# The other order of steps between the eighth tile and the experts, with turns of the identity matrix on TensorE, in an encoder block with a mixture of experts

## The diff under test

- In TensorE's list the turns and the router of the last sample tiles come before the prompt's merges 2 to 4, and merges 3 and 4 after the turn of the affinities.
- Three subtractions for the prompt's low parts (two of weights, one of `m_low`) go from VectorE to GpSimd; the low part of piece 3 goes there too, with a semaphore of its own (`s_plow`).
- VectorE takes the prompt's products between the first five rounds of the search, and scales tile 9 after it has copied the turned columns, not before.
- The first expert's rows are taken up (`x_rows`, `x_high`, `x_low`) before pieces 2 and 3; `gate_up(0, 0)` waits for the first half of them only. The waits for the stores stand behind that.
- For block 1, pieces are split ahead of the waits for the prompt's products, all four `gate_up(1, ...)` run before `gate_up_prompt(0)`, and `gate_up_prompt(1)` follows `turn_hidden(0)`.
- `keep_busy(n)` turns the identity matrix n times into a bank that nobody reads: 36 times ahead of the wait for the found tokens, 12 times after each of `turn(8)` and `turn(9)`.

```diff
--- before.py
+++ after.py
@@ -1600,6 +1600,7 @@
     s_ht, s_hth, s_htl, s_htp = again("ht"), again("hth"), again("htl"), again("htp")
     s_xt, s_xev, s_xh, s_xl = again("xt"), again("xev"), again("xh"), again("xl")
     s_rows, s_rows_first = again("erows"), again("erows_first")
+    s_plow = again("plow")
     s_oact, s_odve, s_oprompt = again("oact"), again("odve"), again("oprompt")
     s_eadd, s_stored, s_last = again("eadd"), again("stored"), again("last")
 
@@ -1608,6 +1609,10 @@
     xin = [t.x_prompt[0], t.x_sample[0]]
     first_d = {b: k for k, (kind, b, i) in enumerate(PIECES_W) if kind == "d" and i == 0}
     first_gu = {b: k for k, (kind, b, i) in enumerate(PIECES_W) if kind == "gu" and i == 0}
+    def piece_split(k):
+
+        return (s_plow, 1) if k == 3 else (s_low, k + 1 if k < 3 else k)
+
     def x_round(b):
 
         return b // FB_N + 1, b % FB_N - 1
@@ -1742,7 +1747,6 @@
         sp.dma_start(gate2[:], t.gates_dram[1].unsqueeze(0).to_broadcast([P, 2, D])).then_inc(s_last, 16)
         for k in range(RAW, NPW):
             kind, b, i = PIECES_W[k - RAW]
-            sp.wait_ge(s_low, k - RAW + 1)
             sp.wait_ge(s_pg if kind == "gu" else s_pd, b + 1)
             load_piece(sp, t, k)
         sp.wait_ge(s_pg, NBLK)
@@ -1788,13 +1792,27 @@
         for tl in range(NS_T - 1):
             residual(tl)
         residual(NS_T - 1)
+        def prompt_weights_low(n):
+            pool.wait_ge(s["wphigh"], n + 1)
+            pool.wait_ge(s["wplow"], n)
+            pool.tensor_tensor(wp_low[n % NWP], wp_raw[n % NWP], wp_high[n % NWP], ALU.subtract).then_inc(s["wplow"], 1)
+
+        def prompt_low(h):
+            pool.wait_ge(s["ph"], h + 1)
+            pool.tensor_tensor(m_low[:, :, 4 * h:4 * h + 4], mergedP[:, 4 * h:4 * h + 4].rearrange("p c (x n) -> p x c n", x=2),
+                               m_high[:, :, 4 * h:4 * h + 4], ALU.subtract)
+            pool.drain()
+            pool.sem_inc(s["pl"], 1)
+
         for n in range(KC):
             prompt_merge(n)
-        pool.wait_ge(s["ph"], 2)
-        pool.tensor_tensor(m_low[:, :, 4:KC], mergedP[:, 4:KC].rearrange("p c (x n) -> p x c n", x=2), m_high[:, :, 4:KC],
-                           ALU.subtract)
-        pool.drain()
-        pool.sem_inc(s["pl"], 1)
+            if n == 3:
+                prompt_weights_low(6)
+            if n == 4:
+                prompt_weights_low(7)
+            if n == 5:
+                prompt_low(0)
+        prompt_low(1)
         pool.wait_ge(s["rows"], 64)
         pool.wait_ge(s["mc"], 1)
         pool.tensor_tensor(row[:], row[:], bias[:], ALU.add)
@@ -1825,6 +1843,8 @@
         gather(rows_s, t.idx_s, 0, s_rows_first, t.xn_dram[0:NSAMPLE])
         for k in range(2):
             pool.wait_ge(s_nd[k], 16 * len(range(k, NT, 2)))
+        pool.wait_ge(s_high, 4)
+        pool.tensor_tensor(w_low[3][:], t.ring[:, 3], w_high[3][:], ALU.subtract).then_inc(s_plow, 1)
         pool.wait_ge(s["idxp"], 1)
         gather(rows_p, t.idx_p, 0, s_rows)
         pool.wait_ge(s["idxq"], 1)
@@ -1936,17 +1956,17 @@
         prompt_merge(1)
         turn(NS_T - 2)
         route(NS_T - 3)
-        prompt_merge(2)
         turn(NS_T - 1)
         route(NS_T - 2)
-        prompt_merge(3)
         route(NS_T - 1)
-        prompt_merge(4)
+        prompt_merge(2)
         pe.wait_ge(s["aff"], 1)
         pe.wait_ge(s["mc"], 1)
         for k in range(QT):
             mm = pe.transpose(ps_aff[0:2 * NE, k * P:(k + 1) * P], lg_s[:, k].rearrange("p h e -> p (h e)"), t.ident[:])
         mm.then_inc(s["at"], 1)
+        prompt_merge(3)
+        prompt_merge(4)
         prompt_merge(5)
         prompt_merge(6)
         prompt_merge(7)
@@ -1960,6 +1980,13 @@
         pe.wait_ge(s["pp"], KC)
         out_part(NS_T + 1, 0)
         out_part(NS_T + 1, 1).then_inc(s["o"], 1)
+        def keep_busy(n):
+
+            for _ in range(n):
+                pe.transpose(bank[2][:, 0:P], t.ident[:], t.ident[:])
+
+        pe.wait_ge(s["scaled"], NS_T + 1)
+        keep_busy(36)
         pe.wait_ge(s["f"], 1)
         pe.transpose(ps_is[:, 0:2 * NE], best_s[:], t.ident[0:2 * NE, 0:2 * NE])
         pe.transpose(ps_is[:, 2 * NE:4 * NE], foundf_s[:], t.ident[0:2 * NE, 0:2 * NE]).then_inc(s["it"], 1)
@@ -1970,8 +1997,10 @@
         mm.then_inc(s["ib"], 1)
         pe.wait_ge(s["cleared"], 1)
         turn(NS_T)
+        keep_busy(12)
         route(NS_T)
         turn(NS_T + 1)
+        keep_busy(12)
 
         def turn_x(e, r):
 
@@ -1996,10 +2025,12 @@
             e = b // FB_N
             k0 = first_gu[b] + i
             if i == 0:
-                pe.wait_ge(s_xl, 2 * (e + 1))
+                pe.wait_ge(s_xl, 2 * e + 1 if e == 0 else 2 * (e + 1))
                 if b >= 1:
                     pe.wait_ge(s_hid, b)
-            pe.wait_ge(s_low, k0 + 1)
+            if b == 0 and i == 2:
+                pe.wait_ge(s_xl, 2)
+            pe.wait_ge(*piece_split(k0))
             wh, wl = w_high[k0 % SPLIT], w_low[k0 % SPLIT]
             for k in range(2):
                 c = 2 * i + k
@@ -2037,7 +2068,7 @@
 
         def down_prompt(b):
             pe.wait_ge(s_htp, b + 1)
-            pe.wait_ge(s_low, first_d[b] + 2)
+            pe.wait_ge(*piece_split(first_d[b] + 1))
             if b % FB_N == 0 and b >= FB_N:
                 pe.wait_ge(s_oprompt, b // FB_N)
             for k in range(4):
@@ -2070,28 +2101,37 @@
         turn_x(0, 0)
         route(NS_T + 1)
         turn_x(0, 1)
+        gate_up(0, 0)
         pe.wait_ge(s["affp"], 1)
         for k in range(2):
             mm = pe.transpose(ps_ip[0:NE, k * P:(k + 1) * P], lg_p[:, k], t.ident[:])
         mm.then_inc(s["atp"], 1)
-        gate_up(0, 0)
         gate_up(0, 1)
         gate_up(0, 2)
+        gate_up(0, 3)
         pe.wait_ge(s["fp"], 1)
         pe.transpose(ps_ip[0:CP, 256:256 + NE], best_p[:], t.ident[0:NE, 0:NE])
         pe.transpose(ps_ip[0:CP, 256 + NE:256 + 2 * NE], foundf_p[:], t.ident[0:NE, 0:NE]).then_inc(s["itp"], 1)
-        gate_up(0, 3)
         pe.wait_ge(s["icolsp"], 1)
         for k in range(2):
             mm = pe.matmul(ps_ip[:, 384 + k * NE:384 + (k + 1) * NE], four_ident[:], cols_p[:, k], start=True, stop=True)
         mm.then_inc(s["ibp"], 1)
-        for b in range(1, NBLK + 1):
+        gate_up(1, 0)
+        gate_up(1, 1)
+        gate_up(1, 2)
+        turn_x(0, 2)
+        gate_up(1, 3)
+        gate_up_prompt(0)
+        turn_hidden(0)
+        turn_x(1, 0)
+        gate_up_prompt(1)
+        down_prompt(0)
+        down(0, 0)
+        down(0, 1)
+        for b in range(2, NBLK + 1):
             if b < NBLK:
                 gate_up(b, 0)
                 gate_up(b, 1)
-            if b == 1:
-                turn_x(0, 2)
-                gate_up_prompt(0)
             turn_hidden(b - 1)
             if has_x(b):
                 turn_x(*x_round(b))
@@ -2279,13 +2319,13 @@
         norm(NS_T + 1)
         piece_high(2)
         modulate(NS_T + 1)
+        x_high(0, 0)
+        act.wait_ge(s["smp"], 1)
+        act.activation(lg_p[:], lg_p[:], ACT.Exp).then_inc(s["expp"], 1)
+        x_high(0, 1)
         for k in range(3):
             act.wait_ge(s_x1d[k], 16 * len(range(k, NT, 3)))
         piece_high(3)
-        act.wait_ge(s["smp"], 1)
-        act.activation(lg_p[:], lg_p[:], ACT.Exp).then_inc(s["expp"], 1)
-        x_high(0, 0)
-        x_high(0, 1)
         for b in range(NBLK + 1):
             if b >= 1:
                 piece_high(first_d[b - 1])
@@ -2295,19 +2335,24 @@
                 x_high(*x_round(b))
             if b + 1 < NBLK:
                 piece_high(first_gu[b + 1])
+            if b == 0:
+                piece_high(first_gu[1] + 1)
+                piece_high(first_gu[1] + 2)
             if b < NBLK:
                 act.wait_ge(s_used, first_gu[b] + 4)
                 act.activation(silu_s[:], ps_g[:], ACT.Silu).then_inc(s_silu, 1)
-            if b + 1 < NBLK:
+            if 1 <= b and b + 1 < NBLK:
                 piece_high(first_gu[b + 1] + 1)
+            if b == 0:
+                piece_high(first_gu[1] + 3)
             if b < NBLK:
                 act.wait_ge(s_pg, b + 1)
                 act.activation(silu_p[:], ps_p[:, 0:P], ACT.Silu).then_inc(s_silup, 1)
-            if b + 1 < NBLK:
+            if 1 <= b and b + 1 < NBLK:
                 piece_high(first_gu[b + 1] + 2)
             if b >= 1 and b % FB_N == 0:
                 give(b // FB_N - 1)
-            if b + 1 < NBLK:
+            if 1 <= b and b + 1 < NBLK:
                 piece_high(first_gu[b + 1] + 3)
 
     def vector(dve):
@@ -2449,34 +2494,22 @@
         prompt_parts(1)
         variance(1, NS_T - 1)
         modulate(NS_T - 2)
-        prompt_parts(2)
+        modulate(NS_T - 1)
         prompt_weights_low(4)
-        modulate(NS_T - 1)
-        prompt_parts(3)
         prompt_weights_low(5)
         dve.wait_ge(s["l"], NS_T)
         centre(lg_s[:].rearrange("p k h e -> p h k e"),
```

(58 more changed lines are left out.)

## The program it belongs to

```python
def expert_choice_ffn(h, w_router, w_gate, w_up, w_down):
    ...
    cap = CAPACITY_FACTOR * n_tok // N_EXPERTS          # 128 for sample, 32 for prompt
    aff = jax.nn.softmax((t @ w_router).astype(jnp.float32), axis=-1)
    gate, idx = lax.top_k(aff.T, cap)
    xe = t[idx]
    a = jnp.einsum('ecd,edf->ecf', xe, w_gate)
    u = jnp.einsum('ecd,edf->ecf', xe, w_up)
    ye = jnp.einsum('ecf,efd->ecd', jax.nn.silu(a) * u, w_down)
    ...

def encoder_layer(...):
    ...
    merged = jax.nn.sigmoid(za) * (y_ret @ w_br_ret) + jax.nn.sigmoid(zb) * (y_hg @ w_br_hg)
    x = x + ga1 * rms_norm(merged @ w_out, g_post1)
    h2 = rms_norm(x, g_pre2) * (1.0 + sc2) + sh2
    x = x + ga2 * rms_norm(expert_choice_ffn(h2, w_router, w_gate, w_up, w_down), g_post2)
    return x
```

## Baseline

| | |
|---|---|
| time, median of 3 | 2814.94 us (2814.88 to 2815.8) |
| profiled execution: its own time, span | 2815.09 us, 2813.4 us |
| TensorE (PE) busy | 2661.0 us, 95% |
| VectorE (DVE) busy | 1783.1 us, 63% |
| ScalarE (ACT) busy | 1343.2 us, 48% |
| GpSimd (POOL) busy | 285.5 us, 10% |
| mean granted TensorE clock | 0.977 of full speed |

### One profiled run, no edit

One profiled execution on the slowest core, in us unless ns is written; L12 is line 12 of the kernel. 1 busy time (PEld: TensorE's weight loads), 2 busy tenths in 40 slices (PEclk: granted clock), 3 DMA queues, 4 the chain that ended last, 5 costly groups with the idle time before them and its releaser, 6 DMA issues. The chain is left out here.

```text
span 2813.4 us, 48439 instructions
## 1 busy us (share of the span) xinstructions
PE 2661.0 (95%) x20554; PEld 2143.2 (76%) x20554; DVE 1783.1 (63%) x2142; ACT 1343.2 (48%) x1425; POOL 285.5 (10%) x264
## 2 busy tenths in 40 slices
PE   5999999999999999977999999999999999999993
PEld 3798888888888877875777777777777777777772
DVE  4575766757512045575777777777777777777775
ACT  5543535445322112534555555555555555555553
POOL 2010010100000022120010101011010101010001
PEclk8999999999999999987999999999999999999997
DMA  9211111110142265554888888888888888888886
GB/s 355 77 32 45 31 34 50 31 45 24 40 168 85 77 218 186 193 191 165 287 295 287 296 288 295 292 292 294 297 286 283 284 289 295 284 294 294 284 293 233
DMA packets 295096, 569.00 MB, mean 202 GB/s; under 512 B 24849, under 2 KB 100449, under 8 KB 294625
## 3 DMA queue, kind: packets, MB, share of 16 engines
q1 hardware_dynamic: 281984, 541.65, 54.2%
q0 software_dynamic: 7680, 20.98, 3.6%
q10 hardware_dynamic: 5216, 3.28, 0.5%
HBM read 518.64 MB, written 47.20 MB: 201 GB/s over the span
## 5 line engine op out<-in xcount | busy, mean ns | idle before, releaser
L2512 DVE TENSOR_TENSOR we_low<-ring,we_high 128x2048 fp32r<-128x2048 f32 x384 | 878.2, 2291 | 367.6 <-ACT we_high L2258 361.2
L2258 ACT ACTIVATE we_high<-ring 128x2048 fp32r<-128x2048 f32 x384 | 734.1, 1913 | 425.7 <-PE bank L2067 279.0
L1333 PE MATMUL ps_a<-h_high,w_high 128*128 128x512 f32 (+1 forms) x696 | 253.1, 364 | 5.3 <-ACT pair L849 5.3
L1334 PE MATMUL ps_a<-h_low,w_high 128*128 128x512 f32 (+1 forms) x696 | 247.5, 356 | 0.0
L1335 PE MATMUL ps_a<-h_high,w_low 128*128 128x512 f32 (+1 forms) x696 | 247.5, 356 | 0.0
L2034 PE MATMUL bank<-ring,xp 128*32 128x256 f32 x4096 | 234.3, 381 | 1.0 <-DVE xp L2531 1.0
L2009 PE MATMUL bank<-we_high,xs_high 128*128 128x512 f32 x512 | 206.6, 403 | 9.0 <-DVE hid_s L2597 3.8
L2065 PE MATMUL bank<-we_high,hidT_high 128*128 128x512 f32 x512 | 206.6, 404 | 0.0
L2034 PEld LDWEIGHTS bank<-ring,xp 128*32 128x32 f32 x4096 | 126.6, 110 | 100.2 <-issue 22.2
L2011 PE MATMUL bank<-we_high,xs_high 128*128 128x512 f32 x512 | 201.1, 393 | 0.0
L2014 PE MATMUL bank<-we_high,xs_low 128*128 128x512 f32 x512 | 200.7, 392 | 0.0
(11 more groups left out here) (342 smaller groups left out, 5006.1 us busy)
## 6 DMA issues: line engine op xcount, KB each, us to landing
ring<-in_w_gate SPq DMA_DIRECT2D x256, 512.0 KB, 10.5
ring<-in_w_up SPq DMA_DIRECT2D x256, 512.0 KB, 11.5
ring<-in_w_down SPq DMA_DIRECT2D x256, 512.0 KB, 6.0
w_raw<-in_w_in SPq DMA_DIRECT2D x52, 512.0 KB, 4.0
w_ring<-in_w_ada SPq DMA_DIRECT2D x20, 1024.0 KB, 8.5
sig_dram<-sig SPq DMA_DIRECT2D x15, 640.0 KB, 5.4
sig_g<-sig_dram SPq DMA_DIRECT2D x16, 512.0 KB, 4.6
yT_dram<-pair SPq DMA_DIRECT2D x8, 640.0 KB, 5.4
```

The costliest lines, as they stand in the source:

```text
L1333: pe.matmul(out, w_high, x_high, start=start, stop=False)
L1334: pe.matmul(out, w_high, x_low, start=False, stop=False)
L2258: act.activation(w_high[k % SPLIT][:], t.ring[:, k % RAW], ACT.Copy).then_inc(s_high, 1)
L2512: dve.tensor_tensor(w_low[k % SPLIT][:], t.ring[:, k % RAW], w_high[k % SPLIT][:], ALU.subtract).then_inc(s_low, 1)
```

## Expected

TensorE was taken to wait on the chain from the token search through indices, gather and expert's rows to the first products; 4.5 + 10 + 3 - 2 + 1 = 16.5 us gave 2798.5 us, range 2792.5 to 2805 us.

## On the chip

The edit saved 0.54% of the run time.

| | before | after |
|---|---|---|
| time, median of 5 | 2814.94 us (2814.41 to 2815.8) | 2800.06 us (2798.66 to 2801.28) |
| ratio after to before | | 0.9946, 95% interval 0.9932 to 0.9959 |
| profiled execution: its own time, span | 2815.09 us, 2813.4 us | 2801.28 us, 2799.5 us |
| mean granted TensorE clock | 0.977 | 0.981 |

What follows compares the result with a forecast made beforehand.

Steps and rivals of the forecast that it cites:

- block 1: From block 1's first product to block 0's last: a removed wait for pieces against a new wait, some 5 us; 1 us gained.
- the order around the first expert's rows: From arrival of the gathered rows to the first product: taking the rows up first was to gain 10 us.
- Earlier indices: VectorE's search for the sample's tokens: indices 4.5 us earlier than 1264.7 us, and the gathered rows as much.
- The clock: First block, 14 us: if the turns hold the clock up, it takes 11, at most 3 us gained.
- GpSimd's piece: Counted against the gain: piece 3's low part on GpSimd may come 2 us late.

## Review

### Why the prediction was right, and where it was off

The forecast was 2798.5 us within 2792.5 to 2805 us, and the kernel took 2800.06 us, 14.9 us less than the kernel before. The forecast's steps are judged here one by one. One of them, block 1, came out the other way, and others made up for part of that.

**The main cause** is the order around the first expert's rows. In the kernel before, VectorE and ScalarE waited for the stores of x1 (the layer's input plus the mixer's gated output) before they split gate and up pieces 2 and 3, and took up the gathered rows only then: 14.05 us passed from the turn of the rows (their transpose on TensorE) to the first product of the experts. With the rows first it is 4.00 us. With only this order undone on the two engines, the changed kernel took 2811.94 us instead of 2800.06 us, 11.9 us of the gain of 14.9 us. The forecast had 10 us for this step, and the stretch gained 10.0 us. Without the turns of the identity matrix it took 4.93 us, so some 0.9 us of the 10.0 us come from the clock.

**But that step works only together with another**, which the forecast didn't see. Put alone into the kernel before, the same order gave 2814.36 us against 2815.48 us, nothing that can be measured: TensorE then waited 3.39 us for the prompt's search, since the turns of its tokens stood ahead of the fourth gate and up piece (piece 3), and that piece's 12 products ran at the low clock behind the wait, 4.53 us instead of 2.94 us. The first product's lead of 8.5 us had shrunk to 3.6 us one block later. With those turns moved behind the piece as well, the kernel took 2807.26 us against 2815.04 us. The traces of these kernels agree: counted from the sample's indices, block 1's first product comes after 42.5 us before, 38.9 us with the rows' order, 34.3 us with both. So the two together are worth 7.8 us without the rest, and the forecast's 10 us, put down to the rows' order by itself, fit the changed kernel in size and were put down to too little.

**Earlier indices, 4.5 us forecast:** 4.7 us in the two traces, and the gathered rows 5.2 us. The found tokens were ready 3.6 us sooner on VectorE (1256.03 instead of 1259.63 us), about the three subtractions of 1.22 us that left the search. With the search's part undone, the changed kernel took 2806.22 us, 6.2 us more, and its indices came 6.1 us later. The trace of the kernel before is an early one: in the five kernels with the old search the indices are ready at 1264.6 to 1267.0 us, in the five with the new one at 1259.2 to 1260.0 us. So the step held, and 4.5 us were, if anything, too little.

**The clock, at most 3 us:** without the turns of the identity matrix the kernel took 2802.15 us, with ratios to the kernel before of 0.9954 (0.9941 to 0.9968) and 0.9946 (0.9932 to 0.9959) that overlap. The traces put them at 1.8 us by block 2. What they do is seen in the granted clock: 0.50 and 0.54 of full speed in the two windows of 10 us from 1260 us on without them, 0.67 and 0.93 with them. They don't do it in every execution: in the kernels with the old order of block 1 and with the two down pieces split earlier, which are the changed kernel up to the end of block 0, the windows have 0.66 and 0.83, and the first 12 products of the experts took 4.37 and 4.38 us instead of 2.86 us (5.20 us without the turns). Little hung on it: in the second of the two, block 1's first product still came only 0.2 us later after the indices than in the changed kernel. The Trainium skill states for the two levels, 1.2 and 2.4 GHz, that 512 columns take 426.7 and 215.7 ns from start to start ("TensorE: Matmul & The Clock Gate", Part 1: The HAM clock gate). In this case's trace the products of 512 columns start every 0.43 us at the low level, which agrees, and every 0.227 us at the high one, a little more than the page has.

**GpSimd's piece, 2 us late:** TensorE waited 1.08 us for it in the changed kernel's trace. In the six other traces with this piece on GpSimd it didn't wait for it; the experts' first 12 products took 4.36 us or more there instead of 2.86 us, and the piece was done by the time it was needed. The subtraction took 5.09 us on GpSimd and 2.28 us on VectorE. The Trainium skill gives 4497 and 2293 ns for an addition of that size on the two ("GPSIMD Engine Reference", 3.1 Elementwise — side-by-side cycle accounting): VectorE agrees, and GpSimd took 4.56 to 5.44 us in the seven traces, from about the page's figure to a fifth above it. In the kernel with the rows first and the tokens turned later, giving the piece to GpSimd changed nothing (2807.33 against 2807.26 us).

**Block 1, 1 us gained: this step failed in its sign.** The forecast set a removed wait for pieces against a new wait of some 5 us of the second prompt product and put the removed one higher. From block 1's first product to block 2's, 35.26 us passed before and 37.81 us after. The new wait came in the forecast's size, 4.94 us: the copy of the turned prompt rows stood on VectorE behind two down pieces (4.49 us). But the waits that went were only 2.41 us for a split piece and 1.02 us for the prompt's rows, which makes 1.5 us more waiting. The 64 prompt products behind the new wait took 5.65 us instead of 3.66 us, since the clock fell to the low level (0.66 from 1310 to 1320 us), and the 48 gate and up products got back 0.8 us (13.71 instead of 14.49 us). With the two down pieces split earlier, so that the wait was gone, the kernel took 2795.39 us, 4.7 us less than the changed one. With the old order of block 1 it took 2799.48 us, and 36.5 us passed in this stretch: only 1.3 of the 2.6 us lost there are the order's. The other 1.2 us are block 1's first 24 products, 8.39 us instead of 7.22 us at a clock of 0.69. Why the clock was lower there than in the kernel before stays open.

The forecast was 1.6 us too low. By the stretches of the two traces, block 1 is off by more than that, 3.6 us between 1 us gained and 2.6 us lost. The other terms came to 16.9 us (5.2, 10.0 and 1.7), against 15.5 us forecast, and made up for part of it. That the sum came so near owes something to errors of opposite sign.

### What to carry to other kernels

When engines run fixed lists, put what feeds the bound engine's next work ahead of waits for stores that only free a buffer, and then look at the next thing in the bound engine's own list: a small instruction that waits for a side search can hold up products that are ready, and hide the gain of the first move. Parts of such a change don't add up, so do one alone and undo one alone: here the same part was worth 11.9 us taken away and 1.1 us, unresolved, put in, and the three parts undone one at a time (the turns of the identity matrix, the rows' order, the search) cost 2.1 (unresolved), 11.9 and 6.2 us, more together than the 14.9 us gained. And a product that starts sooner has gained nothing yet if the engine waits at the next handover: follow one product of each block through to where both kernels run alike.

### What the runs showed of the hardware

- The low clock isn't tied to one long wait. With the two down pieces split earlier and the 4.94 us wait removed, the 64 products of the prompt still took 5.00 us instead of the 3.66 us of the same products at full clock; ahead of them TensorE had been busy 8.18 us of 10 at a clock of 1.00, with waits of 0.81 and 1.36 us. The windows of that run:

```profile
1300.00:1310.00 10.00, 8.18 (x91) 5.25 (x89) 6.17 (x7) 0.87 (x2) 4.95 (x3) 1.00 0.34 96
1310.00:1320.00 10.00, 9.65 (x109) 5.60 (x110) 5.88 (x7) 5.10 (x5) 0.00 (x0) 0.83 0.99 349
```

- Why the clock fell there stays open. Whether it was the two short waits or the narrow products (32 columns of weights at a time) was not tried.
- The same instructions meet a different clock from one execution to the next. In the same run as above, whose code is the changed kernel's up to the end of block 0, the first 12 products of the experts start behind a wait of 0.73 us and take 4.38 us, up to the row below them. In the changed kernel they start behind 0.37 us and take 2.86 us (1273.57 to 1276.43 us).

```profile
1273.17 0.80 PE L2040 MATMUL bank<-we_high,xs_high 128*128 128x512 f32 x1 [0.73 <-DVE xs_low L2571]
...
1277.55 0.38 PE L2107 MATMUL bank<-ident,lg_p 128*16 128x128 f32 x2
```

- GpSimd's subtraction of 128x2048 took 5.09 us in the changed kernel and between 4.56 and 5.44 us in six other runs, beside 2.28 us on VectorE.
